# Values products one slot later beside the turns, and the head mean of squares as two F32R products

## The diff under test

The values of step k stand at the end of slot 2k + 3, just ahead of the turn of step k + 2; those of the last step stand in slot 1 of the next phase (in the last phase, at its end). The folds follow them, and the last two folds of a phase move into the next phase. For the 16 head means of the phases, GpSimd still makes the squares in F32; ScalarE makes their F32R high part from `head_t`, GpSimd subtracts it for the low part, and TensorE makes two F32R products with the constant, which VectorE copies into an F32R tile once. The cost model counts a mean as 1,024 columns instead of 2,048, and counts the values in their new slots. The second mean of the last phase moves from slot 6 to slot 8, and two rows of `work` share space with others to make room for the new tiles.

```diff
-LAST_AT = {2: (("M", 0), 0), 6: (("M", 1), 0)}
+LAST_AT = {2: (("M", 0), 0), 8: (("M", 1), 0)}
+FOLD_LATE = {0: 2, 2: 3}
+ROW_OFF[0, 3] = ROW_OFF[0, 7] + 4 * P
+FREE_AT[0, 3] = (0, STEP_END[(0, 3)])
+FREE_HALF = {(0, 7): (-1, STEP_END[(0, 1)])}
+SQUARE_AT, SQUARE_HIGH, SQUARE_LOW = 32, 33, 34
...
-    return 2048 if kind == "M" else 800
+    return 1024 if kind == "M" else 800
...
-        if s >= 2 and (s % 2 == 0 or s == NS - 1):
-            cost += 2 * step_columns(s // 2 - 1)
+        if s % 2 == 1:
+            cost += 2 * step_columns((s // 2 - 1) % NSTEPS)
...
 # TensorE, small_group
-                    pe.wait_ge(squared, 2 * ph - 1 + j)
-                    mm(out, head_mean, mean_t[:], start=True, stop=True).then_inc(small_done, 1)
+                    pe.wait_ge(square_lo, 2 * ph - 1 + j)
+                    mm(out, head_mean, mean_hi[:], start=True, stop=False)
+                    mm(out, head_mean, mean_lo[:], start=False, stop=True).then_inc(small_done, 1)
...
 # TensorE, attention
-                    if first == 0 and s >= 2 and s % 2 == 0:
+                    if first == 0 and s >= 3 and s % 2 == 1:
                         values(ph, br, s // 2 - 1)
+                    if s == 1 and ph >= 2:
+                        values(ph - 1, 1 - br, NSTEPS - 1)
...
-                if first == 0:
+                if units == "last":
                     values(ph, br, NSTEPS - 1)
...
 # ScalarE
+            def square_high(ph, j):
+                if j == 0:
+                    act.wait_ge(folded, 1 if before(ph, 2) else 4 * (ph - 1) - 1)
+                else:
+                    act.wait_ge(folded, 4 * (ph - 1) + 1)
+                av(mean_hi[:], head_t[:, chunk_of(ph, j)], ACT.Square).then_inc(square_hi, 1)
...
-                    if units_before is not None and not (kind == "sb" and before(i, 1)) and s == 0:
-                        fold(ph - 1, 3)
-                    for f in range(3):
-                        if first == 0 and s == 2 * FOLD_END[f] + 1:
+                    if ph >= 2 and s in FOLD_LATE:
+                        fold(ph - 1, FOLD_LATE[s])
+                    for f in range(2):
+                        if first == 0 and s == 2 * FOLD_END[f] + 2:
                             fold(ph, f)
+                    if not last and s == SQUARE_HIGH:
+                        square_high(ph + 1, 0)
...
 # GpSimd
+            def square_low(ph, j):
+                n = 2 * (ph - 1) + j
+                pool.wait_ge(squared, n + 1)
+                pool.wait_ge(square_hi, n + 1)
+                gp.tensor_tensor(mean_lo[:], mean_t[:], mean_hi[:].bitcast(F32), ALU.subtract).then_inc(square_lo, 1)
...
-                            if (group, j) == ("M", 0) and h == 0:
-                                square_chunk(ph, 1)
+                            if (group, j) == ("M", 0):
+                                (square_chunk, square_low)[h](ended[0], 1)
```

More of the change, by code:

```diff
@@ L107 @@
 _at = 0
-for _h, _n in ((0, 6), (0, 7), (1, 6), (1, 7), (0, 3), (0, 2), (1, 3), (1, 2), (0, 1), (0, 0), (1, 1), (1, 0), (1, 5), (1, 4), (0, 5)):
+for _h, _n in ((0, 6), (0, 7), (1, 6), (1, 7), (0, 2), (1, 3), (1, 2), (0, 1), (0, 0), (1, 1), (1, 0), (1, 5), (1, 4), (0, 5)):
     ROW_OFF[_h, _n] = _at
@@ L254, in hymba_step @@
         samp = sb("samp", [P, 8, 3, NSAMP])
-        consts = sb("consts", [P, 2, P])
-        ident, head_mean = (consts[:, n, :] for n in range(2))
+        ident = sb("ident", [P, P])[:]
+        head_mean = sb("head_mean", [P, P], F32R)[:]
         bias_all = sb("bias_all", [P, 8])
@@ L284, in hymba_step @@
         k_lo1 = sb("k_lo1", [P, SEQ], F32R, main)
+        with ExitStack() as begin:
+            rows_raw = sb("rows_raw", [P, D + P], F32, begin)
+            pre_row, mean_raw = rows_raw[:, 0:D], rows_raw[:, D:D + P]
         v_st1 = sb("v_st1", [P, NBLK, 4, HD], F32R, main)
@@ L291, in hymba_step @@
         head_t = sb("head_t", [P, SEQ], F32, main)
-        mean_t = sb("mean_t", [P, 512], F32, main)
+        mean_hi = sb("mean_hi", [P, 512], F32R, main)
+        with ExitStack() as whole:
+            mean_t = sb("mean_t", [P, 512], F32, whole)
+        mean_lo = sb("mean_lo", [P, 512], F32R, main)
         tables = sb("tables", [P, 2, SEQ], F32, main)
         x_in = [work[:, D * t:D * t + D] for t in range(9)]
-        pre_row = work[:, 9 * D:10 * D]
         junk = head_t
@@ L356, in hymba_step @@
         stage_out = [sem(f"stage_out{b}") for b in range(2)]
+        mean_in = sem("mean_in")
+        mean_set = sem("mean_set")
         squared = sem("squared")
+        square_hi = sem("square_hi")
+        square_lo = sem("square_lo")
         rooted = sem("rooted")
@@ L550, in _ @@
             sp.dma_start(pre_row, pre_norm_w[0:1, :].to_broadcast((P, D))).then_inc(rows_in, 16)
-            sp.dma_start(consts[:], c_square[:, 0:2, :]).then_inc(rows_in, 16)
+            sp.dma_start(ident, c_square[:, 0, :]).then_inc(rows_in, 16)
             sp.dma_start(mask_t[:], c_square[:, 2, :]).then_inc(rows_in, 16)
@@ L554, in _ @@
             load_tile(0, 0, 0, "K")
+            sp.dma_start(mean_raw, c_square[:, 1, :]).then_inc(mean_in, 16)
             for t in range(2, 9):
@@ L751, in small_group @@
                 if kind == "M":
-                    pe.wait_ge(squared, 2 * ph - 1 + j)
-                    mm(out, head_mean, mean_t[:], start=True, stop=True).then_inc(small_done, 1)
+                    if isinstance(ph, int) and ph == 2 * NPAIR + 1:
+                        pe.wait_ge(squared, 2 * ph - 1 + j)
+                        mm(out, head_mean.bitcast(F32), mean_t[:], start=True, stop=True).then_inc(small_done, 1)
+                        return
+                    pe.wait_ge(square_lo, 2 * ph - 1 + j)
+                    mm(out, head_mean, mean_hi[:], start=True, stop=False)
+                    mm(out, head_mean, mean_lo[:], start=False, stop=True).then_inc(small_done, 1)
                     return
@@ L947, in attention @@
                         first_output(*FIRST_OUT[s])
-                if first == 0:
+                if units == "last":
                     values(ph, br, NSTEPS - 1)
+            pe.wait_ge(mean_set, 1)
             attention("dl", -1, "first", None, first=LEAD_FROM)
@@ L1001, in sample_means @@
                 pe.wait_ge(s_squared, 1 if first == 0 else 2)
-                mm(o_bank[:, 1, NSAMP * first:NSAMP * end], head_mean, t_all[:, first:end, :].rearrange("p e n -> p (e n)"),
+                mm(o_bank[:, 1, NSAMP * first:NSAMP * end], head_mean.bitcast(F32), t_all[:, first:end, :].rearrange("p e n -> p (e n)"),
                    start=True, stop=True).then_inc(s_mean, 1)
@@ L1099, in follow @@
                         av(turn[:, j % 2, 0:n_p], turn[:, j % 2, 0:n_p], ACT.Exp, scale=-1.0).then_inc(gate_act, 1)
+                    if (kind, j) == ("M", 0):
+                        square_high(ph, 1)
+            def square_high(ph, j):
[4 more added lines that the diff above has]
+                av(mean_hi[:], head_t[:, chunk_of(ph, j)], ACT.Square).then_inc(square_hi, 1)
             def fold(ph, which):
@@ L1283, in attention @@
                 if last:
+                    fold(ph, 2)
                     sample_exp(0)
@@ L1488, in _ @@
             dve.wait_ge(consts_in, 16 * 4)
+            dve.wait_ge(mean_in, 16)
+            ve.tensor_copy(head_mean, mean_raw).then_inc(mean_set, 1)
             ve.memset(head_t[:], 0.0)
@@ L1513, in copy_scores @@
                     r = ROWS.index((h, n))
-                    when, step = FREE_AT[h, n]
-                    if c == 0 and not (before(a, 1) and when < 0):
+                    when, step = FREE_AT[h, n] if c == 0 else FREE_HALF.get((h, n), (-1, 0))
+                    if step and not (before(a, 1) and when < 0):
                         dve.wait_ge(turned, NSTEPS * (a + when) + step)
@@ L1631, in attention @@
                     evacuate(*ended_at(now, then, s, 0))
[L1632 to L1635, removed]
+                    if ph >= 2 and s - 1 in FOLD_LATE:
+                        fold(ph - 1, FOLD_LATE[s - 1])
+                    for f in range(2):
+                        if first == 0 and s == 2 * FOLD_END[f] + 3:
                             fold(ph, f)
@@ L1814, in attention @@
                 now, then = projections(kind, i, units, units_before)
-                if first == 0:
-                    square_chunk(ph, 0)
                 for s in range(first, NS):
@@ L1824, in attention @@
                         for group, j in ended[3][1]:
-                            if (group, j) == ("M", 0) and h == 0:
-                                square_chunk(ph, 1)
+                            if (group, j) == ("M", 0):
+                                (square_chunk, square_low)[h](ended[0], 1)
                             split_after(ended[0], group, j, h)
+                    if not last and s == SQUARE_AT:
+                        square_chunk(ph + 1, 0)
```

(2 more changed lines are left out.)

## The computation

```python
def gated_branch(o, g, norm_w):
    y = o * lax.rsqrt(jnp.mean(o * o, axis=-1, keepdims=True) + NORM_EPS)   # mean over one head's 64 values
    y = y.reshape(b, t, h * dh) * norm_w
    return y * jax.nn.silu(g)

def prompt_layer(...):
    h = rmsnorm(x, pre_w)
    q_sb, k_sb, v_sb, g_sb, q_dl, k_dl, v_dl, g_dl = in_projection(h, w_in)   # 1024 -> 4096 columns
    o_sb = stick_breaking_prompt(q_sb, k_sb, v_sb, sb_b)
    o_dl = combine_by_denominator(*dilated(q_dl, k_dl, v_dl, slopes))
    y = concatenate([gated_branch(o_sb, g_sb, sb_w), gated_branch(o_dl, g_dl, dl_w)]) @ w_out
    return x + rmsnorm(y, post_w)
```

## Where the time went without the edit

| what | before |
|---|---|
| median of 3 runs | 864.95 us (864.24 to 868.03) |
| the profiled execution's own time | 866.77 us |
| its span | 865.0 us |
| TensorE products busy | 811.1 us (94%) |
| TensorE weight loads busy | 711.5 us (82%) |
| VectorE busy | 566.8 us (66%) |
| ScalarE busy | 471.4 us (55%) |
| GpSimd busy | 304.5 us (35%) |
| chain that ended last, by engine | PE 69%, issue 11%, DVE 6%, ACT 6%, POOL 5% |
| mean granted TensorE clock | 0.985 of full speed |

### Profiler output for the unedited kernel

The page is one execution under the profiler, slowest core; times in us unless marked ns, Lnnn a source line. Parts: engine busy times, 40 slices in busy tenths (PEclk is TensorE's granted clock), DMA queues, the critical chain, the costliest instruction groups (busy, mean ns, idle before and its releaser), DMA issues.

```text
span 865.0 us, 15273 instructions
## 1 busy us (share of the span) xinstructions
PE 811.1 (94%) x5544; PEld 711.5 (82%) x5544; DVE 566.8 (66%) x1166; ACT 471.4 (55%) x918; POOL 304.5 (35%) x250
## 2 busy tenths in 40 slices
PE   3999999999989999999999999989988887999997
PEld 2888889989878899898889989978877765777775
DVE  5747887776768677767786776678766873323433
ACT  6516665544576654436675544566655874434432
POOL 2225554121445532214554322155610442322321
PEclk9999999999999999999999999999999899899999
DMA  8131122222312221322131213212213755777621
GB/s 289 44 106 51 44 57 57 69 46 79 107 42 48 78 75 34 91 83 66 34 87 38 66 43 94 86 51 46 80 51 97 287 156 163 214 234 219 207 74 49
DMA packets 140237, 83.02 MB, mean 96 GB/s; under 512 B 44418, under 2 KB 134274, under 8 KB 139906
## 3 DMA queue, kind: packets, MB, share of 16 engines
q1 hardware_dynamic: 138498, 69.46, 27.8%
q10 hardware_dynamic: 1664, 12.58, 4.4%
HBM read 64.98 MB, written 25.43 MB: 105 GB/s over the span
## 4 chain that ended last, share of the span: by engine, by line
PE 69%; issue 11%; DVE 6%; ACT 6%; POOL 5%; SPq 2%; DMA 1%; DVEq 0%; POOLq 0%; ACTq 0%
PE proj_bank L720 12%; PE proj_bank L722 11%; PE proj_bank L721 11%; PE sc_bank L965 9%; PE sc_bank L803 6%; PE sc_bank L818 5%; PE o_bank L838 3%; PE o_bank L839 3%; POOL w_lo L1776 2%; PE sc_bank L753 2%; PE o_bank L901 2%; PE proj_bank L845 2%; POOL work L1800 1%; POOL w_hi L1774 1%; PE sc_bank L1009 1%
## 5 line engine op out<-in xcount | busy, mean ns | idle before, releaser
L720 PE MATMUL proj_bank<-h_hi,w_hi 128*128 128x384 f32 (+1 forms) x768 | 279.0, 363 | 0.0
L722 PE MATMUL proj_bank<-h_hi,w_lo 128*128 128x384 f32 (+1 forms) x768 | 253.2, 330 | 0.0
L721 PE MATMUL proj_bank<-h_lo,w_hi 128*128 128x384 f32 (+1 forms) x768 | 252.1, 328 | 0.0
L1499 DVE TENSOR_TENSOR split<-sc_bank,split 128x512 fp32r<-128x512 f32 (+1 forms) x160 | 101.3, 633 | 110.6 <-ACT split L1156 109.4
L720 PEld LDWEIGHTS proj_bank<-h_hi,w_hi 128*128 128x128 f32 x768 | 146.1, 190 | 19.9 <-issue 16.6
L1800 POOL TENSOR_TENSOR work<-work 128x896 f32<-128x896 f32 (+7 forms) x64 | 95.0, 1489 | 182.2 <-DVE work L1545 182.2
L721 PEld LDWEIGHTS proj_bank<-h_lo,w_hi 128*128 128x128 f32 x768 | 146.6, 191 | 3.4 <-issue 3.4
L722 PEld LDWEIGHTS proj_bank<-h_hi,w_lo 128*128 128x128 f32 x768 | 145.3, 189 | 0.0
L1156 ACT ACTIVATE split<-sc_bank 128x512 fp32r<-128x512 f32 (+1 forms) x160 | 88.0, 550 | 98.6 <-PE sc_bank L818 97.8
L1774 POOL CAST w_hi<-w_raw 128x512 fp32r<-128x512 f32 x64 | 51.2, 800 | 161.0 <-PE proj_bank L722 108.1
L818 PE MATMUL sc_bank<-consts,work 128*128 128x128 f32 x576 | 91.7, 278 | 9.3 <-ACT work L1177 6.0
(11 more groups left out here) (163 smaller groups left out, 1329.8 us busy)
## 6 DMA issues: line engine op xcount, KB each, us to landing
w_raw<-in_w_in_dram SPq DMA_DIRECT2D x64, 256.0 KB, 2.8
work<-in_x_prompt_dram SPq DMA_DIRECT2D x8, 512.0 KB, 7.9
tables<-in_c_prompt_table_dram ACTq DMA_DIRECT2D x8, 512.0 KB, 4.1
out_dram<-in_cache_k_dil_dram ACTq DMA_DIRECT2D x8, 512.0 KB, 4.1
out_dram<-in_cache_v_dil_dram ACTq DMA_DIRECT2D x8, 512.0 KB, 3.9
kc<-in_cache_k_sb_dram SPq DMA_DIRECT2D x64, 64.0 KB, 1.9
vc<-in_cache_v_sb_dram SPq DMA_DIRECT2D x64, 64.0 KB
wo_raw<-in_w_out_dram SPq DMA_DIRECT2D x8, 512.0 KB, 7.8
```

The lines of the kernel that those rows point to most:

```text
L720: mm(o, w_hi[s][:, k, :], h_hi[:, k, c0:c0 + n_all], start=(k == 0), stop=False)
L721: mm(o, w_hi[s][:, k, :], h_lo[:, k, c0:c0 + n_all], start=False, stop=False)
L722: last = mm(o, w_lo[s][:, k, :], h_hi[:, k, c0:c0 + n_all], start=False, stop=(k == NK - 1))
L1499: ve.tensor_tensor(a_lo[:, k % 2, 0:n], turn_bank(name, ("T", k), odd)[:, 0:n], a_hi[:, k % 2, 0:n].bitcast(F32), ALU.subtract).then_inc(l ...
```

## Expected

TensorE, 94% busy, was taken to set the pace from 62 to 610 us and mostly elsewhere. 865.0 less 6.4, 7 and 3, plus 3 given back, gives 851.6 us; forecast 854 us, range 848 to 862.

## Measured

Change in run time: +0.58%.

The changed kernel is slower: 870.16 us against 864.54 us (medians of 8 runs each), a ratio of 1.0058 with a 95% interval of 1.004 to 1.0076. The two profiled executions differ by less, since that of the kernel before was one of its longer ones: with the change a span of 867.9 us (own time 869.74 us) against 865.0 us (866.77 us) before.

A forecast was written before the change was run, and what follows sets the result against it.

The forecast's parts named there:

- The mean costs 0.40 us less, 16 times: 6.4 us: On TensorE, two F32R products of 0.23 us each replace an F32 mean of about 0.86 us, saving 6.4 us over 16 means.
- Most of the 7.7 us of the values' waits goes: At phase ends between 62 and 610 us, TensorE's values products mostly stop waiting for the low part: 7 us saved.
- the forecast gave back 3 us: Turns' waits for probabilities and free banks, 5.3 and 2.8 us, stay or grow as TensorE runs ahead: 3 us added.
- Three microseconds of waits in the last two phases: Of 6.5 us lost to the values' waits in the last two phases, half was counted as saved: 3 us.
- Setup counted as nothing: Added ScalarE square and GpSimd subtraction have slack; setting values beside turns costs nothing; the sum has no term for the constant's copy.
- The strongest way to the other side, that the turns' waits double: Turns' waits double by 8 us, with TensorE waiting at second means: about 867 us; slower by over 0.5% had chance 0.06.
- Its other part, TensorE standing 1 us at the second mean of each phase: The second mean waits for a later fold, square, high part and GpSimd subtraction: 1 us in each of 8 phases.

## Looking back

### Why the prediction was wrong

The main cause of the outcome, 5.6 us more where 10.5 us less was forecast, is that the change turned work and short waits of TensorE into longer waits, and its clock stood at half more often. Its mean granted clock was 0.978 with the change and 0.986 to 0.988 without, over many runs; at 864 us those differences are, as an estimate, 7 to 9 us of clock lost. That explains the sign, and about half of the 16 us between forecast and outcome; the rest is savings that did not arrive and waits that came in addition, told below. What shows that the clock costs time: with three of TensorE's waits of 3.5 us filled by 14 useless products each, the kernel took 864.66 us, level with the kernel before (ratio 1.0003), at a clock of 0.984. The turn behind each wait started no earlier, 76.96 us after the phase's first mean against 76.90 us; the stretch behind it took 6.13 us in place of 7.68 us. The kernel before shows the same price by itself: its second such phase end, with half clock behind, took 7.6 us from turn to mean (413.16 to 420.77), its third, without, 6.2 us (578.05 to 584.23). So the kernel before pays at two of these three phase ends as well, and in the profiled executions the change lost against it in other places too: 2.6 us ahead of the first mean, 1.4 us in the third dilated phase, behind which the clock fell only after the change (83.25 to 84.62 us from first mean to first mean), 3.6 us in the last phase. Where the clock fell in the timed runs is not on record.

Point by point:

- *The mean costs 0.40 us less, 16 times: 6.4 us.* Right in size: 0.47 us in place of about 0.86 us. But it did not arrive in full. The stick-breaking phases shorten by 0.5 to 0.6 us (80.16, 80.24 and 80.21 us to 79.52, 79.76 and 79.76 us); the first two dilated phases, two means each, only from 84.74 and 84.67 us to 84.58 and 84.57 us, and the third grew. In the first two TensorE's saving became a longer wait at the phase end.
- *Most of the 7.7 us of the values' waits goes.* This step failed. The wait for the last step's low part did vanish, and the wait of the next phase's first turn for probabilities grew in its place, from 0.17 to 3.53 us at the same phase end; over the main stretch, 62 to 610 us, the turns' waits for probabilities went from 5.3 to 16.8 us, 11.5 us more, where the forecast gave back 3 us for these and the waits for free banks together. The timeline of ScalarE before had shown it: the high part of the last step starts at 246.18 us, and the exponential that the next turn needs at 247.02 us, on the same engine, in order, and ends at 248.08 us. TensorE's next obligatory work sat within 1 us behind the wait that was taken away, so less than 1 us was to be had at each of these phase ends:

```profile
246.18 0.47 ACT L1156 ACTIVATE split<-sc_bank 128x384 fp32r<-128x384 f32 x1
246.55 0.51 ACT L1099 ACTIVATE turn<-turn 128x384 f32<-128x384 f32 x1
247.02 1.06 ACT L1177 ACTIVATE work<-work 128x1024 f32<-128x1024 f32 x1
```

- *Three microseconds of waits in the last two phases.* Wrong in sign: the waits there for the low part went from 6.5 to 7.1 us, the longest of them, 2.50 us at the end of the seventh phase, stayed as it was, and the last phase lost 3.6 us between its first mean and the mean of slot 34 (45.98 to 49.60 us). The forecast kept its eye on the values, while the gating by the second mean moved from 669.92 to 677.34 us; a store to DRAM waits for it, and the loads of the output weights stand behind that store in one queue. With that mean back in its old slot alone, 2.9 us of the 3.6 us came back and the kernel took 867.06 us (ratio 1.0011, against 1.0058 for the whole change).
- *Setup counted as nothing.* The F32R copy of the constant stood ahead of the first scores and made TensorE wait 2.2 us instead of 1.1 us; with half clock behind it in the profiled run, the first mean came 2.6 us late (90.96 to 93.55 us). With the copy made by GpSimd and awaited only at the first mean, in a run with two other mends, it came at 90.27 us. Part of the 2.6 us, about 1 us, is a later rise of the clock at 24 us, which the change does not explain.
- *The strongest way to the other side, that the turns' waits double:* this part of it came true, more than twofold; what it left out was the clock after them. Its other part, TensorE standing 1 us at the second mean of each phase, did not come: in these phases the trace shows no wait of TensorE for a mean's squares.

The profiled spans add up by these stretches: 2.6 us more to the first mean, 1.2 us less over the next seven phases, 3.6 us more in the last, 2.1 us less behind it: 2.9 us, as measured. The tail's gain goes with one half-clock stretch that was shorter in this execution (739 to 742 us against 733 to 740 us); whether the timed runs, 5.6 us apart, have it is not on record.

The Trainium skill, "TensorE: Matmul & The Clock Gate", section "HAM oscillation — how this bites in real kernels", says that long waits between bursts of products put TensorE's clock back, so that the next burst starts at the lower rate. This case's traces agree: a wait of 3.53 us, then half clock for most of 251 to 255 us. What the traces do not settle is when a given wait brings the clock down: behind waits of 2.4 us it fell twice and stayed up once in the kernel before, and behind the same 2.2 us at the start it fell in the profile of the change and not in that of a variant whose first square of each phase stood two slots later.

Undone one at a time, neither part is the sole culprit: values moved alone gave a ratio of 1.0044, the two-product mean alone 1.0021. That each loses through the clock is read from their median clocks (0.978 and 0.9815) and not tested by itself. What sets the length of a dilated phase, so that TensorE's saving does not shorten it, was settled in part only: a square of 1.04 us on GpSimd, moved behind the difference of the rows, was worth 0.53 us of each in one profiled execution. The new places of two rows of `work`, which all variants share, were not undone.

### What to carry to other kernels

Before counting a wait as gain, look for the next thing that the waiting engine needs and when that is ready: the gain is the distance between the two, often much less than the wait. On TensorE a longer idle stretch can cost twice, once as a wait and once as half clock behind it (about 1.5 us each time here), so compare the granted clock of all runs before explaining a difference by instructions; and an operation made later moves everything that stands behind it in an in-order queue, a store and a weight load among them.

### What the hardware showed that was not expected

Work that nobody reads made the kernel faster: 42 added products of 128x512 in idle time, and the time went from a ratio of 1.0058 to 1.0003. Seven changed kernels of nearly the same program held median clocks from 0.978 to 0.9845, and their ratios to the kernel before mostly go with these: 1.0058 and 1.0044 at 0.978, 1.0021 at 0.9815, 1.0011 and 1.0003 at 0.984, 0.9996 at 0.9845. Only the kernel with the later square falls out of the row, with 1.0022 at 0.978. The kernels differ in their work too, so this is a likeness and not a proof.
